# Group B's query/key columns projected ahead of group A's queries, squares of x behind the key/value stage, head norms of keys and queries apart

## The chip, the cores and the metric

The kernel runs on all 8 cores of one Trainium2 chip. Each core computes 128 rows of the output (one quarter of one of the two requests) and nothing is exchanged between cores. The time is that of the slowest core, in device microseconds.

## The reference, cut to what matters

```python
h = rms_norm(x, norm_attn_g)
proj = h @ w_in                       # columns: qa 512 | ka 128 | va 128 | qb 512 | kb 512 | vb 512
qa = rope_2d_axial(rms_norm(qa, q_norm_g), s)      # per head of 64
ka = rope_2d_axial(rms_norm(ka, k_norm_g), s)
ya = global_gqa_attention(qa, ka, va)              # group A: 8 heads, 2 key heads, all 512 tokens
yb = neighbourhood_attention(qb, kb, vb, nat_rel_bias, rows)   # group B: 8 heads, clamped window
y = concatenate([rms_norm(ya, out_norm_a_g), rms_norm(yb, out_norm_b_g)])
x = x + y @ w_out
u = square(relu(rms_norm(x, norm_mlp_g) @ w_up))   # 1024 -> 4096
return rms_norm(x + u @ w_down, final_norm_g)
```

All is float32, with a relative accuracy that one pass of the fast matmul type does not give.

## The kernel before

Every product is made of three matmuls: each operand is held as a high part (`w_hi`, `x_hi`, type fp32r) and the rest (`w_lo`, `x_lo`), and high x high, high x low and low x high are summed in PSUM. The weights come as 96 pieces of 128 x 1024 (512 KB). For each piece ScalarE (ACT) makes the high part by a cast (L855), and VectorE (DVE) the low part by a subtraction, `w_lo = w_raw - w_hi` (L1064); both inputs of that subtraction lie in SBUF. For the pieces in `LO_ON_POOL` GpSimd (POOL) makes it (L1375). TensorE (PE) waits for the high part before the first two passes and for the low part before the third (`passes`, L576 and L580), or for both (`three`, L536 to L538). `hi_split`, `lo_dve`, `lo_pool` and `w_used` count pieces; there are 8 slots for high parts and 13 (later 27) for raw and low ones.

There is no scheduler. Each engine executes its own list, written out by hand, in order, and the lists meet at semaphores. The projection runs in four stages, each over the 8 blocks of 128 rows of `w_in`:

- KV (pieces 0 to 7, `IN_KV`): keys and values of group A for 4 token tiles. A piece here is 769 columns wide: x transposed, 256 weight columns and the norm's gain. ACT makes `x_hi` (L869), DVE `x_lo` (L1078).
- QA (4 pieces of two row blocks each): queries of group A, 24 matmuls of 512 columns.
- QK (8 pieces): queries of group B and keys of two tiles, 72 matmuls.
- V (4 pieces of two row blocks, `values_in`): values of group B, 48 matmuls, between which the attention of group B begins.

The row norm of x is applied behind the projection. ACT squares the raw x (`square_x`, L863), DVE adds the eight squares in seven additions (`add_squares`, L1074, both inputs in SBUF), PE sums over the rows by eight small matmuls with ones (L595), ACT takes the root (`x_rms`), DVE the reciprocal (`rstd`). ACT then moves the projections out of PSUM with that factor: `pj_q` (L883), `pj_kv` (L885) and, for group B, `qkb` (L903), which PE turns by 12 transposes (`turn`, L605) before the first scores of group B. The heads of group A have a norm of their own: squares into `rt` (L889, L890), sums `hss` (L1096), roots `hrms`, reciprocals `hr`, and then on DVE the rotation with `tab_q` and `tab_k`, which POOL computes from the DMA'd `tables` (L1367, L1368) as soon as these have landed.

SP issues all DMAs in one order: the KV, QA and first QK pieces, `tables`, the other QK pieces, `ident`, V pieces with the bias between them, then w_out and the MLP's weights. A piece whose slot was used before waits for `w_used`, and the pieces that reuse the slots of x also for `x_sq_ready`.

Behind the projection come the attention (`scores`, `turn_probs`, `values_b`, `values_a`), w_out (`out_b`, `out_product`) and the MLP (`up`, `down`), some 92 us in which PE works piece by piece.

Of the kernel before, what the change touches and what calls it, by code (L numbers as in the profile page):

```python
# [208 lines left out]
def encoder_program(nc, xkv_in, x_in, w_in, bias_c, final_gain, w_out, w_up, w_down, tables_c,  # L209
                    ident_c, y_out):  # L210
    with ExitStack() as ctx:
# [268 lines left out]
        def _(sp):  # L480
            def load_piece(n):
# [6 lines left out]
                dst, src = w_raw[:, SLOT[n], 0:X_ROW] if n < IN_QA else raw(n), piece(n)  # L488
# [16 lines left out]

# [27 lines left out]
        def _(pe):  # L533
# [155 lines left out]
            pe.wait_ge(prep_lo, PREP_KB0 + 1)
            scores(0)  # L690
            values_in(4)
            scores(1)
            values_in(5)
# [154 lines left out]
        def _(act):  # L848
# [38 lines left out]
            split(IN_QK + 3)  # L887
            act.wait_ge(pj_ready, 1 + TILES)
# [544 lines left out]
```

## Time and profile before

| | us |
|---|---|
| median of 3 runs (195.9 to 196.55) | 196.05 |
| the profiled execution | 196.24 |
| its span, on core 0, the slowest | 194.5 |
| spans of the other cores | 193.1 to 194.1 |
| PE busy | 181.9 (94%) |
| DVE busy | 152.8 (79%) |
| ACT busy | 146.6 (75%) |
| POOL busy | 12.3 (6%) |

The span goes from the first to the last instruction of the slowest core; the execution lies 1.7 us around it. A busy share is an average: PE is at 94%, but its missing 6% lie in the first 32 us, in two short places of the attention and in the last 5 us. In a timeline a row starts with the time from the span's start, then the duration. Consecutive matmuls overlap: a matmul of 512 columns is shown with 0.39 us, but the next one starts 0.23 us after it.

### The profile page before, as it was taken

Reading aid. Unit: us, or ns where it says so; the run is one execution under the profiler, and the core shown is the slowest. Engines: PE = TensorE matmul, PEld = TensorE weight load, DVE = VectorE, ACT = ScalarE, POOL = GpSimd, SP = SyncE. Lnnn points to the kernel's source line nnn. Section 1 sums busy time; section 2 is a strip of 40 time slices with the busy share of each in tenths; the row PEclk is TensorE's granted clock in tenths of the full one; section 3 lists DMA queues with packets and bytes.
Section 4 is the critical chain, followed back from the end, with each engine's and each line's share of the span. In section 5 each row is a group of like instructions: output and inputs, shape, how many; then the busy total and the mean of one; then the engine's idle time right before and its main releaser. Section 6 shows DMA issues by size and latency. Waiting matters only on the chain.

```text
span 194.5 us, 2737 instructions; the slowest of 8 cores (193.1 to 194.5 us)
## 1 busy us (share of the span) xinstructions
PE 181.9 (94%) x980; PEld 150.7 (78%) x980; DVE 152.8 (79%) x208; ACT 146.6 (75%) x231; POOL 12.3 (6%) x13
## 2 busy tenths in 40 slices
PE   7679689999999999999999999999999999999980
PEld 7679358778868788988687888888888888888880
DVE  0469694699793989718999999999969999599521
ACT  3778564987829896989369999998789777996112
POOL 0000001400000000067000000000000000000130
PEclk9999999999999999999999999999999999999997
DMA  5999999999999999307999999999999999991003
GB/s 134 265 314 251 324 333 282 339 284 312 332 342 301 297 305 410 143 0 175 309 270 336 340 292 334 321 349 329 295 322 322 372 319 320 325 350 53 0 3 108
DMA packets 16158, 52.56 MB, mean 270 GB/s; under 512 B 1680, under 2 KB 2064, under 8 KB 16144
## 3 DMA queue, kind: packets, MB, share of 16 engines
q1 hardware_dynamic: 16144, 52.38, 84.7%
q8 instruction: 8, 0.13, 0.3%
q14 instruction: 6, 0.05, 0.1%
HBM read 51.85 MB, written 0.52 MB: 269 GB/s over the span
## 4 chain that ended last, share of the span: by engine, by line
PE 69%; DVE 9%; DMA 8%; ACT 7%; issue 3%; SPq 2%; ACTq 0%; DVEq 0%
PE ps L536 18%; PE ps L538 17%; PE ps L537 17%; DMA w_raw<-w_in 8%; DVE w_lo L1064 5%; PE ps L576 5%; PE ps L662 3%; PE ps L580 3%; ACT w_hi L855 2%; SPq L491 2%; PE ps L792 2%; PE ps L637 2%; DVE x_sq L1074 1%; ACT probs L933 1%; PE ps L605 1%
## 5 line engine op out<-in xcount | busy, mean ns | idle before, releaser
L1064 DVE TENSOR_TENSOR w_lo<-w_raw,w_hi 128x1024 fp32r<-128x1024 f32 (+1 forms) x63 | 70.1, 1145 | 7.5 <-ACT w_hi L855 6.8
L855 ACT CAST w_hi<-w_raw 128x1024 fp32r<-128x1024 f32 (+1 forms) x66 | 62.2, 980 | 9.3 <-DMA w_raw<-w_in 5.6
L1064 DVE TENSOR_TENSOR late_lo<-late_raw,w_hi 128x1024 fp32r<-128x1024 f32 x24 | 28.0, 1222 | 4.3 <-ACT w_hi L855 4.2
L536 PE MATMUL ps<-w_hi,uT_hi 128*128 128x512 f32 (+1 forms) x72 | 26.7, 371 | 0.0
L538 PE MATMUL ps<-w_hi,uT_lo 128*128 128x512 f32 (+1 forms) x72 | 26.4, 367 | 0.0
L855 ACT CAST w_hi<-late_raw 128x1024 fp32r<-128x1024 f32 x24 | 24.2, 1056 | 2.4 <-PE ps L538 2.4
L536 PE MATMUL ps<-w_hi,x1T_hi 128*128 128x512 f32 x64 | 25.4, 397 | 0.0
L538 PE MATMUL ps<-w_hi,x1T_lo 128*128 128x512 f32 x64 | 25.0, 390 | 0.0
L537 PE MATMUL ps<-w_lo,x1T_hi 128*128 128x512 f32 x42 | 16.4, 390 | 0.0
L537 PE MATMUL ps<-late_lo,uT_hi 128*128 128x512 f32 (+1 forms) x44 | 15.9, 362 | 0.0
L538 PEld LDWEIGHTS ps<-w_hi,uT_lo 128*128 128x128 f32 x72 | 13.5, 188 | 2.4
L536 PEld LDWEIGHTS ps<-w_hi,uT_hi 128*128 128x128 f32 x72 | 13.5, 188 | 2.3
L536 PEld LDWEIGHTS ps<-w_hi,x1T_hi 128*128 128x128 f32 x64 | 12.0, 188 | 2.9 <-DVE w_lo L1064 0.3
L538 PEld LDWEIGHTS ps<-w_hi,x1T_lo 128*128 128x128 f32 x64 | 12.0, 188 | 2.6
L1078 DVE SCALAR_TENSOR_TENSOR x_lo<-w_raw,x_hi 128x512 fp32r<-128x512 f32 x8 | 6.0, 751 | 9.4 <-ACT x_hi L869 9.4
L580 PE MATMUL ps<-w_lo,x_hi 128*128 128x512 f32 x32 | 10.4, 406 | 1.4 <-DVE w_lo L1064 1.2
L576 PE MATMUL ps<-w_hi,x_hi 128*128 128x512 f32 x32 | 10.2, 401 | 1.2 <-ACT w_hi L855 1.1
L537 PE MATMUL ps<-w_lo,uT_hi 128*128 128x512 f32 (+1 forms) x28 | 10.5, 374 | 0.0
L1375 POOL TENSOR_TENSOR w_lo<-w_raw,w_hi 128x1024 fp32r<-128x1024 f32 x3 | 7.1, 2406 | 47.9 <-ACT w_hi L855 47.9
L576 PE MATMUL ps<-w_hi,x_lo 128*128 128x512 f32 x32 | 9.9, 392 | 0.0
L869 ACT ACTIVATE x_hi<-w_raw 128x512 fp32r<-128x512 f32 x8 | 5.7, 718 | 5.1 <-DMA w_raw<-xkv 5.1
L580 PEld LDWEIGHTS ps<-w_lo,x_hi 128*128 128x128 f32 x32 | 5.9, 188 | 4.4 <-DVE w_lo L1064 3.3
(147 smaller groups left out, 334.0 us busy)
## 6 DMA issues: line engine op xcount, KB each, us to landing
w_raw<-w_up SPq DMA_DIRECT2D x21, 512.0 KB, 16.2
late_raw<-w_down SPq DMA_DIRECT2D x19, 512.0 KB, 14.7
w_raw<-w_in SPq DMA_DIRECT2D x16, 512.0 KB, 16.9
w_raw<-w_down SPq DMA_DIRECT2D x13, 512.0 KB, 17.5
w_raw<-w_out SPq DMA_DIRECT2D x8, 512.0 KB, 17.8
w_raw<-xkv SPq DMA_DIRECT2D x8, 384.5 KB, 9.6
early_raw<-w_up SPq DMA_DIRECT2D x6, 512.0 KB, 12.8
late_raw<-w_up SPq DMA_DIRECT2D x5, 512.0 KB, 10.7
```

The source lines that it names most:

```text
L491: sp.dma_start(dst, src).then_inc(landed(n)[0], 16)
L536: nc.tensor.matmul(out, a_hi, b_hi, start=first, stop=False, skip_group_check=shared)
L537: nc.tensor.matmul(out, a_hi, b_lo, start=False, stop=False, skip_group_check=shared)
L538: return nc.tensor.matmul(out, a_lo, b_hi, start=False, stop=last, skip_group_check=shared)
L576: nc.tensor.matmul(ps[bank][:, :], x[:, k, tok(t)], hi(n)[:, c0:c0 + BANK], start=first and x is x_hi, stop=False)
L580: mm = nc.tensor.matmul(ps[bank][:, :], x_hi[:, k, tok(t)], lo(n)[:, c0:c0 + BANK], start=False, stop=last)
L662: mm = nc.tensor.matmul(ps[Y_BANKS[GRP_A]][:, h * HD:(h + 1) * HD], turned[:, b % T_SLOTS, tok(t)], pj_kv[:, v0:v0 + HD], start=(t == 0), ...
L855: nc.scalar.copy(hi(n), raw(n)).then_inc(hi_split, 1)
L869: nc.scalar.mul(x_hi[:, k, :], x_raw(k), x_gain(k)).then_inc(x_hi_ready, 1)
L1064: nc.vector.tensor_tensor(lo(n), raw(n), hi(n).bitcast(F32), ALU.subtract).then_inc(lo_dve, 1)
L1078: nc.vector.scalar_tensor_tensor(x_lo[:, k, :], x_raw(k), x_gain(k), x_hi[:, k, :].bitcast(F32), ALU.mult, ALU.subtract).then_inc(x_lo_rea ...
L1375: nc.gpsimd.tensor_tensor(lo(n), raw(n), hi(n).bitcast(F32), ALU.subtract).then_inc(lo_pool, 1)
```

## The change

The load order becomes KV, QK (first four pieces), `tables`, QK (other four), `ident`, QA, bias, V. PE's stages follow it: KV, QK, QA, V. The small matmuls over the squares stand ahead of the sixth QK piece, and the 12 transposes of `qkb` in the middle of QA. ACT makes no squares in the KV stage; they stand in pairs behind the first four QK pieces, and DVE's seven additions behind the second to the fourth piece. The norms of group A's heads are done for the keys first and for the queries later. The attention's order is redrawn: `scores(0)` stands behind one row block of V, the scores' banks alternate, `out_b(0)` stands ahead of `values_a(3)`, and two more low parts of w_out (OUT + 1, OUT + 3) are made by POOL.

```diff
-LO_ON_POOL = [OUT + 5, OUT + 6, OUT + 7]
+LO_ON_POOL = [OUT + i for i in (1, 3, 5, 6, 7)]
...
-PAIR_BANKS = (0, 1, 0, 0, 1, 0, 1, 0)
+PAIR_BANKS = (1, 0, 1, 0, 0, 1, 0, 1)
...
             for k in range(DT):
-                if k == 1:
+                if k == 5:
                     pe.wait_ge(x_sq_sum, 7)
...
+            for k in range(DT):
+                mm = passes(IN_QA + k // 2, k, ((QA_BANK, 0, k % 2 * QA_COLS),), k == 0, k == DT - 1)
+                if k % 2:
+                    mm.then_inc(w_used, 1)
+                if k == 3:
+                    pe.wait_ge(ident_landed, 16)
+                    pe.wait_ge(qkb_ready, 3)
+                    turn(PREP_QB, lambda j: qkb[:, 0, j * P:(j + 1) * P])
...
             values_in(0)
+            pe.wait_ge(prep_lo, PREP_KB0 + 1)
+            scores(0)
             values_in(1)
-            pe.wait_ge(ident_landed, 16)
-            pe.wait_ge(qkb_ready, 3)
-            turn(PREP_QB, lambda j: qkb[:, 0, j * P:(j + 1) * P])
...
+            out_b(0)
             values_a(3)
-            out_b(0)
...
                 split(IN_KV + k)
-                if k:
-                    square_x(k - 1)
-            split(IN_QA)
-            square_x(DT - 1)
-            splits(IN_QA + 1, IN_QK + 2)
+            for i in range(4):
+                split(IN_QK + i)
+                square_x(2 * i)
+                square_x(2 * i + 1)
+            splits(IN_QK + 4, IN_QK + 6)
             act.wait_ge(x_ms_ready, 1)
...
-                if k in (3, 5, 7):
-                    add_squares(k - 3, k - 2, (x_sq_ready, k - 1))
-            split(IN_QA)
+            splits(IN_QK, IN_QK + 2)
+            add_squares(0, 1, (x_sq_ready, 2))
+            add_squares(2, 3, (x_sq_ready, 4))
+            split(IN_QK + 2)
+            add_squares(4, 5, (x_sq_ready, 6))
+            add_squares(0, 2, (x_sq_sum, 2))
+            split(IN_QK + 3)
             add_squares(6, 7, (x_sq_ready, DT))
-            add_squares(0, 2, (x_sq_sum, 2))
-            split(IN_QA + 1)
-            add_squares(4, 6, (x_sq_sum, 4))
-            split(IN_QA + 2)
+            add_squares(4, 6, (x_sq_sum, 5))
             add_squares(0, 4, (x_sq_sum, 6))
-            splits(IN_QA + 3, IN_QK + 2)
+            splits(IN_QK + 4, IN_QK + 6)
```

**DVE, behind the KV stage.** `w_lo` are the subtractions of a weight piece, `x_sq` the additions of squares. Before, the pieces are those of QA (after three additions that stand inside the KV stage):

```order
L1064 TENSOR_TENSOR w_lo<-w_raw,w_hi 128x1024
L1074 TENSOR_TENSOR x_sq<-x_sq 128x512 x2
L1064 TENSOR_TENSOR w_lo<-w_raw,w_hi 128x1024
L1074 TENSOR_TENSOR x_sq<-x_sq 128x512
L1064 TENSOR_TENSOR w_lo<-w_raw,w_hi 128x1024
L1074 TENSOR_TENSOR x_sq<-x_sq 128x512
L1064 TENSOR_TENSOR w_lo<-w_raw,w_hi 128x1024 x3
L1092 RECIPROCAL rstd<-x_rms 128x4
```

Now the pieces are those of QK:

```order
L1069 TENSOR_TENSOR w_lo<-w_raw,w_hi 128x1024 x2
L1079 TENSOR_TENSOR x_sq<-x_sq 128x512 x2
L1069 TENSOR_TENSOR w_lo<-w_raw,w_hi 128x1024
L1079 TENSOR_TENSOR x_sq<-x_sq 128x512 x2
L1069 TENSOR_TENSOR w_lo<-w_raw,w_hi 128x1024
L1079 TENSOR_TENSOR x_sq<-x_sq 128x512 x3
L1069 TENSOR_TENSOR w_lo<-w_raw,w_hi 128x1024 x2
L1098 RECIPROCAL rstd<-x_rms 128x4
```

All seven additions stand here now, and all of them ahead of the fifth piece's low part.

**ACT, from the root of x's squares to `qkb`.** The casts are those of pieces of `w_in`, `pj` and `qkb` come out of PSUM. Before:

```order
L877 ACTIVATE x_rms<-ps,eps 128x4
L855 CAST w_hi<-w_raw 128x1024
L883 ACTIVATE pj<-ps,rstd 128x512
L885 ACTIVATE pj<-ps,rstd 128x256 x4
L855 CAST w_hi<-w_raw 128x1024
L889 ACTIVATE rt<-pj 128x512
L890 ACTIVATE rt<-pj 128x512
L855 CAST w_hi<-w_raw 128x1024
L895 ACTIVATE hrms<-hss,eps 128x16
L855 CAST w_hi<-w_raw 128x1024 x5
L899 ACT_TABLE_LOAD
L899 ACTIVATE table_load<-eps 128x1
```

Now:

```order
L877 ACTIVATE x_rms<-ps,eps 128x4
L855 CAST w_hi<-w_raw 128x1024
L884 ACTIVATE pj<-ps,rstd 128x256 x4
L855 CAST w_hi<-w_raw 128x1024
L888 ACTIVATE rt<-pj 128x512
L855 CAST w_hi<-w_raw 128x1024 x2
L894 ACTIVATE hrms<-hss,eps 128x8
L855 CAST w_hi<-w_raw 128x1024 x2
L901 ACTIVATE qkb<-ps,rstd 128x512 x3
```

Before, eight casts and a table load stood between `x_rms` and `qkb`; now six casts do, and the table load comes later.

**SP, the head of the load queue.** `w_raw<-w_in` with 128x2x512 is QA or V, with 128x1024 QK. Before:

```order
L491 DMA w_raw<-xkv 128x769 x8
L491 DMA w_raw<-w_in 128x2x512 x4
L491 DMA w_raw<-w_in 128x1024 x4
L499 DMA tables<-tables_c 128x784
L491 DMA w_raw<-w_in 128x1024 x4
L502 DMA ident<-ident_c 128x128
```

Now:

```order
L491 DMA w_raw<-xkv 128x769 x8
L491 DMA w_raw<-w_in 128x1024 x4
L495 DMA tables<-tables_c 128x784
L491 DMA w_raw<-w_in 128x1024 x4
L498 DMA ident<-ident_c 128x128
L491 DMA w_raw<-w_in 128x2x512 x4
```

`tables` stood behind eight pieces of w_in, and stands now behind four.

## Rows read from the trace of the kernel before

**Rows 1.** The page: busy time of the two busiest engines.
```profile
PE 181.9 (94%) x980; PEld 150.7 (78%) x980; DVE 152.8 (79%) x208; ACT 146.6 (75%) x231; POOL 12.3 (6%) x13
```

**Rows 2.** Busy time by stretch, core 0; the first line names the columns.
```profile
core 0: us, PE busy (x) PEld busy (x) DVE busy (x) ACT busy (x) POOL busy (x), PEclk, DMA share, GB/s
...
20.00:31.50 11.50, 9.01 (x36) 6.01 (x35) 9.40 (x10) 6.72 (x7) 0.00 (x0) 1.00 1.01 327
31.50:47.20 15.70, 15.62 (x73) 12.57 (x72) 12.04 (x13) 12.81 (x19) 2.69 (x2) 1.00 0.99 299
...
96.00:120.00 24.00, 24.00 (x112) 19.44 (x111) 23.50 (x33) 22.23 (x34) 0.00 (x0) 1.00 0.99 315
```

**Rows 3.** Timeline of PE, core 0: start, duration, operation, [idle before and releaser].
```profile
21.28 0.50 PE L576 MATMUL ps<-w_hi,x_hi 128*128 128x512 f32 x1 [1.10 <-ACT w_hi L855]
...
22.54 0.50 PE L580 MATMUL ps<-w_lo,x_hi 128*128 128x512 f32 x1 [0.53 <-DVE w_lo L1064]
...
24.88 0.50 PE L580 MATMUL ps<-w_lo,x_hi 128*128 128x512 f32 x1 [0.68 <-DVE w_lo L1064]
...
31.48 0.95 PE L595 MATMUL ps<-ones,x_sq 128*128 128x1 f32 x8
32.28 0.93 PE L576 MATMUL ps<-w_hi,x_hi 128*128 128x512 f32 x3
...
47.17 0.39 PE L536 MATMUL ps<-w_hi,x_hi 128*128 128x512 f32 x1
47.40 0.39 PE L537 MATMUL ps<-w_lo,x_hi 128*128 128x512 f32 x1
...
49.89 1.47 PE L605 MATMUL ps<-ident,qkb 128*128 128x128 f32 x12
```

**Rows 4.** Timeline of PE, core 0, the only waits behind 47 us.
```profile
76.06 1.25 PE L637 MATMUL ps<-ident,probs 128*128 128x128 f32 x8 [0.21 <-ACT turned L945]
...
94.59 0.44 PE L769 MATMUL ps<-ident,x 128*128 128x128 f32 x2 [0.31 <-DVE x L1282]
```

**Rows 5.** Timeline of ACT, core 0.
```profile
20.18 1.04 ACT L855 CAST w_hi<-w_raw 128x1024 fp32r<-128x1024 f32 x1 [1.38 <-DMA w_raw<-w_in]
21.13 0.63 ACT L863 ACTIVATE x_sq<-w_raw 128x512 f32<-128x512 f32 x1
21.67 1.03 ACT L855 CAST w_hi<-w_raw 128x1024 fp32r<-128x1024 f32 x1
...
25.27 1.05 ACT L855 CAST w_hi<-w_raw 128x1024 fp32r<-128x1024 f32 x1 [0.28 <-DMA w_raw<-w_in]
26.50 1.05 ACT L855 CAST w_hi<-w_raw 128x1024 fp32r<-128x1024 f32 x1 [0.18 <-DMA w_raw<-w_in]
...
32.46 0.26 ACT L877 ACTIVATE x_rms<-ps,eps 128x4 f32<-128x4 f32 x1 [2.54 <-PE ps L595]
...
34.14 1.57 ACT L885 ACTIVATE pj<-ps,rstd 128x256 f32<-128x256 f32 x4
...
47.37 1.85 ACT L903 ACTIVATE qkb<-ps,rstd 128x512 f32<-128x512 f32 x3 [0.45 <-PE ps L580]
```

**Rows 6.** Timeline of DVE, core 0.
```profile
21.26 1.23 DVE L1064 TENSOR_TENSOR w_lo<-w_raw,w_hi 128x1024 fp32r<-128x1024 f32 x1 [1.56 <-ACT w_hi L855]
22.40 1.29 DVE L1074 TENSOR_TENSOR x_sq<-x_sq 128x512 f32<-128x512 f32 x2
...
33.70 1.37 DVE L1064 TENSOR_TENSOR w_lo<-w_raw,w_hi 128x1024 fp32r<-128x1024 f32 x1 [0.76 <-ACT w_hi L855]
...
89.60 2.73 DVE L1064 TENSOR_TENSOR w_lo<-w_raw,w_hi 128x1024 fp32r<-128x1024 f32 x1 [0.33 <-ACT w_hi L855]
```

**Rows 7.** Timeline of POOL, core 0.
```profile
33.52 0.46 POOL L1367 TENSOR_TENSOR tab_q<-tables 128x128 f32<-128x128 f32 x1 [32.54 <-DMA tables<-tables_c]
33.94 2.27 POOL L1368 TENSOR_TENSOR tab_k<-tables 128x512 f32<-128x512 f32 x1
84.11 7.14 POOL L1375 TENSOR_TENSOR w_lo<-w_raw,w_hi 128x1024 fp32r<-128x1024 f32 x3 [47.90 <-ACT w_hi L855]
```

**Rows 8.** Timeline of POOL, core 7.
```profile
32.30 1.29 POOL L1368 TENSOR_TENSOR tab_k<-tables 128x512 f32<-128x512 f32 x1
```

**Rows 9.** Timeline of DVE, core 7.
```profile
32.38 2.29 DVE L1064 TENSOR_TENSOR w_lo<-w_raw,w_hi 128x1024 fp32r<-128x1024 f32 x1 [0.76 <-ACT w_hi L855]
```

More of the change, by code:

```diff
@@ L487, in load_piece @@
                     sp.wait_ge(x_sq_ready, SLOT[n] + 1)
[L488 removed]
+                dst, src = w_raw[:, SLOT[n], 0:X_ROW] if n < IN_QK else raw(n), piece(n)
                 if len(src.shape) == 3:
@@ L606, in turn @@
                 mm.then_inc(prep_turned, 1)
+            for k in range(DT):
[6 more added lines that the diff above has]
+                    turn(PREP_QB, lambda j: qkb[:, 0, j * P:(j + 1) * P])
+                    for prep in (PREP_KB0, PREP_KB1):
+                        turn(prep, lambda j: qkb[:, 1 + j % 2, (2 * (prep - PREP_KB0) + j // 2) * P:
+                                                 (2 * (prep - PREP_KB0) + j // 2 + 1) * P])
             def operands(i, half):
@@ L679, in _ @@
             values_in(0)
+            pe.wait_ge(prep_lo, PREP_KB0 + 1)
+            scores(0)
             values_in(1)
-            pe.wait_ge(ident_landed, 16)
-            pe.wait_ge(qkb_ready, 3)
-            turn(PREP_QB, lambda j: qkb[:, 0, j * P:(j + 1) * P])
-            for prep in (PREP_KB0, PREP_KB1):
-                turn(prep, lambda j: qkb[:, 1 + j % 2, (2 * (prep - PREP_KB0) + j // 2) * P:
-                                         (2 * (prep - PREP_KB0) + j // 2 + 1) * P])
+            pe.wait_ge(pj_ready, TILES + 1)
+            scores(1)
             values_in(2)
             values_in(3)
[L689 to L693, printed above, removed]
             pe.wait_ge(prep_lo, PREP_KB1 + 1)
@@ L697, in _ @@
             turn_probs(0)
-            values_in(6)
+            values_in(4)
             pe.wait_ge(max_ready, 4)
+            scores(3)
+            turn_probs(1)
+            values_in(5)
+            pe.wait_ge(max_ready, 6)
             pe.wait_ge(queries_turned, 1)
@@ L703, in _ @@
             turn(PREP_KA, lambda j: pj_kv[:, j * KV:j * KV + KVH * HD])
-            turn_probs(1)
+            values_in(6)
+            turn_probs(2)
             values_in(7)
-            pe.wait_ge(max_ready, 6)
-            scores(3)
+            pe.wait_ge(max_ready, 8)
             pe.wait_ge(prep_lo, PREP_KA + 1)
             scores(4)
-            turn_probs(2)
+            turn_probs(3)
             values_b(0)
-            pe.wait_ge(max_ready, 8)
+            values_b(1)
             scores(5)
-            turn_probs(3)
-            values_b(1)
             turn_probs(4)
@@ L886, in _, with root_heads @@
                               rstd[:, t:t + 1]).then_inc(pj_ready, 1)
[L887 to L889 removed]
+            split(IN_QK + 7)
+            act.wait_ge(pj_ready, TILES)
             nc.scalar.activation(rt[:, 0, AH * HD:].rearrange("p (t h d) -> p t h d", h=KVH, d=HD), key_part(pj_kv),
                                  ACT.Square).then_inc(head_sq_ready, 1)
[L892 to L901 removed]
+            splits(IN_QA, IN_QA + 2)
+            def root_heads(part, cols):
+                act.wait_ge(hss_ready, part)
+                nc.scalar.activation(hrms[:, cols], hss[:, cols], ACT.Sqrt, bias=eps[:, 0:1],
+                                     scale=1.0 / HD).then_inc(hrms_ready, 1)
+            root_heads(1, slice(AH, AH + TILES * KVH))
+            splits(IN_QA + 2, IN_V)
+            act.wait_ge(w_used, IN_QA)
             for i, (bank, t) in enumerate(((QB_BANK, 0), (KB_BANKS[0], 0), (KB_BANKS[1], 1))):
@@ L917, in _ @@
                 prep_high(prep, kbT_hi[:, 2 * i:2 * i + 2, :].rearrange("p j k -> p (j k)"))
-                if i == 0:
-                    split(IN_V + 3)
+            split(IN_V + 1)
+            act.wait_ge(w_used, IN_V)
+            nc.scalar.mul(pj_q, ps[QA_BANK][:, :], rstd[:, 0:1]).then_inc(pj_ready, 1)
+            act.wait_ge(pj_ready, 1 + TILES)
+            nc.scalar.activation(rt[:, 0, 0:AH * HD], pj_q, ACT.Square).then_inc(head_sq_ready, 1)
+            split(IN_V + 2)
+            root_heads(2, slice(0, AH))
+            nc.scalar.activation(table_load[:, 1:2], eps[:, :], ACT.Exp)
             def exponent(unit):
@@ L970, in _ @@
             prep_high(PREP_KA, kT_hi[:, :])
+            exponents(3)
+            keep_turned(2)
             split(OUT)
@@ L973, in _ @@
             nc.scalar.mul(vb[:, 0, :], ps[VB_BANKS[0]][:, :], rstd[:, 0:1]).then_inc(vb_ready, 1)
-            exponents(3)
-            keep_turned(2)
             exponents(4)
```

106 lines of the change are left out of this document (51 added, 55 removed).

## Prediction, made before the changed kernel ran

> **What bounds the kernel now.** I read the page first: PE is busy for 181.9 of 194.5 us [rows 1], so only what moves PE's own stream counts. Then the busy time by stretch [rows 2]: from 96 to 120 us PE is busy for 24.00 of 24.00 us (it goes on so through the MLP), so a shift made earlier is carried to the end unchanged. Between 20 and 31.5 us it is busy for 9.01 of 11.50. The timeline of PE says why [rows 3]: it starts QA at 21.28, after 1.10 us for the first cast, and then waits for low parts from DVE, up to 22.54 and 24.88, and shorter ones. A matmul of 512 columns takes a step of 0.23 us (47.17 to 47.40). From 21.28 to the transposes of `qkb` at 49.89 are 28.6 us; 108 matmuls (24 QA, 72 QK, 12 V) are 24.6 and the small matmuls 0.8 (31.48 to 32.28), which leaves 3.2 us lost. Behind that only two waits are left, 0.21 and 0.31 us as shown [rows 4], with the restart behind each some 0.3 and 0.4. So the prize is 3.2 us in the projection and 0.7 later.
>
> **The KV stage** loses eight squares on ACT, 0.54 us each (21.13 to 21.67) [rows 5]. On the slowest core this buys nothing: QA's first cast waited for its DMA until 20.18, not for ACT [rows 5], and the first QK piece has the same place and size in the queue. PE starts at 21.28 as before.
>
> **QK first, by its own durations.** Steps: a cast on ACT 0.95 (20.18 to 21.13), a square 0.54, a low part on DVE 1.14 (21.26 to 22.40), an addition 0.60 to 0.65 (two in 1.29) [rows 5, 6]. A QK piece takes PE 9 x 0.23 = 2.05 us, 1.37 of it before the low part is wanted. ACT: casts start at 20.18, 22.2, 24.2, 26.3, 28.3, with two squares between them. DVE: low parts of pieces 1 and 2 end at 22.4 and 24.4, two additions 25.6, piece 3 26.8, two additions 28.0, piece 4 29.1, three additions 31.1 (two of them wait for the one just before), piece 5 32.2. PE wants the fourth low part at 28.9 and gets it at 29.2, and the fifth at 31.4 and gets it at 32.3: 1.2 us lost with two restarts. The small matmuls then start at 33.1.
>
> **From there to `qkb`.** Before, `x_rms` began 0.98 us behind the start of the small matmuls (31.48, 32.46) [rows 3, 5]; so at 34.1 now. ACT's list to the end of `qkb` is x_rms 0.2, six casts 5.7, four `pj_kv` 1.45, one square 0.5, a root 0.2 and `qkb` 1.85 (durations of [rows 5]): 9.9 us, end 44.0. PE has 0.8 + three QK pieces 6.15 + two QA pieces 2.75 and small restarts, and stands at 43.0. So the moved transposes bring a wait of 1.0 us for ACT. What is queued behind it on PE are two QA pieces, the whole V stage and all scores. They start at 44.0; adding the 24 matmuls that now come behind them (5.5, and 0.2 for restarts) makes 49.7, against 49.89 before. The finer interleaving (more changes of kind on PE, about 0.1 us each) eats that 0.2. By these terms alone the projection is **a draw**: 1.2 + 1.0 us in two new waits and the restarts stand for the 3.2 before.
>
> **The term that decides: `tables`.** `tables` now follows four pieces of w_in, not eight. Its landing before is seen where POOL starts, 33.52 [rows 7]; now it takes the place of the fifth piece, which was cast at 26.50 as it landed, one position behind 25.27 [rows 5]. With 392 KB for 512 it lands at about 26.3 to 27. POOL has two operations on it, 0.4 and 1.29 us when undisturbed [rows 7, 8]. How these stand to DVE is in the rows: on core 7 `tab_k` started at 32.30, DVE's low part at 32.38 took 2.29 us and not 1.23 [rows 6, 8, 9]: it ended 1.08 us behind POOL's end at 33.59. On core 0 DVE had started first (33.70) and took 1.37, and POOL's `tab_k`, 33.94, took 2.27 [rows 6, 7]. The same at 89.60: the low part took 2.73 us while POOL made its third one (84.11 + 7.14 = 91.25) [rows 6, 7]. So a DVE operation with two inputs in SBUF and a POOL operation do not run together; who comes second waits. Before, the tables fell into a stretch in which DVE had been idle (0.76 us ahead of the operation at 33.70 [rows 6]), and PE had its low parts in stock: 15.62 of 15.70 busy [rows 2]. Now they fall between 26 and 31 us, where DVE is the late engine and works without a pause at `x_sq` and `w_lo`, all with two SBUF inputs. Bounds: below nothing it cannot be, since POOL gives DVE nothing; 0 if POOL never gets its turn between DVE's operations before the fifth low part; 0.4 + 1.29 = 1.7 if both do. I take **1.7**: two of the three additions wait for their predecessor's semaphore, so DVE lets go twice, and on five of the eight cores (2, 4, 5, 6, 7, all with `tab_k` in 1.29 us like [rows 8]) POOL was not held up at all, while on three (0, 1, 3, like [rows 7]) it was the one to wait. The fifth low part then ends at 33.9, the small matmuls start at 34.8, and x_rms, ACT's list, `qkb` and PE follow 1.7 later, since none of them has a reserve.
>
> The Trainium skill, in "SBUF — State Buffer", section "Who interferes with whom", calls it one port pair that DVE and GpSimd lock for a whole instruction, and says that a VectorE `tensor_tensor` is concerned only with both inputs in SBUF. By that the whole 1.7 is due; by the largest stretch of this stage that a row shows, 2.29 - 1.23 = 1.06 on one operation, it would be 1.1, and the sum 0.6 lower (the first is what I take above, from the durations in rows 7 and 8).
>
> **The attention and w_out.** The new order ahead of `turn_probs(8)`: two low parts fewer on DVE (2 x 1.14) and ACT's exponents further ahead, so the wait at 76.06 should go: 0.3 us gained [rows 4]. At 94.59 PE waited for DVE, which was behind the 2.73 us operation [rows 4, 6]; ACT reaches the last casts of w_out about 0.3 us earlier relative to PE, so some 0.3 of 0.4 goes too. The two new POOL operations, 2.4 us each, overlap mostly DVE operations that read PSUM; their price is 0 to 1 us on a DVE that has reserve there, so I take 0. `out_b(0)` ahead of `values_a(3)` releases the MLP's loads 1.8 us earlier, which only adds reserve. Gain 0.6 us, bounds 0 and 0.7.
>
> **DMA issue.** Pieces that reuse x's slots now wait for squares until 21.7 and later. At that time the queue holds three pieces and the tables, some 6 us at one piece in 1.2 to 2.5 us [rows 5], so it doesn't run dry; cost 0.
>
> **The sum.** Against the profiled execution: 196.24 + 0 (projection) + 1.7 (tables) - 0.6 = 197.3. That execution lay 0.2 above the median of the runs, so I predict **197.1 us**. Less than 0.3%, 0.6 us, can't be told from no change: 195.5 to 196.6 is "the same".
>
> **The rivals.**
> 1. *The tables are harmless.* POOL waits until DVE has a real pause, behind the fifth low part, or PE finds its low parts anyway. For it: on three of eight cores POOL was the one to wait. Against: on the other five DVE was. Then 196.05 + 0 - 0.6 = 195.4; half of it gives 196.3. Chance 0.25: 0.12 faster, 0.13 the same.
> 2. *QK first fills PE better than I add up.* This is the change's evident aim: 2.05 us of PE work per piece against 1.14 + 0.6 on DVE. If the casts and additions keep ahead and ACT reaches `qkb` in time, both new waits (2.2 us) go, and the time is 196.05 - 0.6 - 2.2 = 193.3 without a price for the tables and 195.0 with all of it. For it: DVE has 0.3 us of reserve per piece. Against: seven additions are 4.3 us in four pieces' time. It decides at the fifth low part: by 31.4 us. Chance 0.15: 0.10 faster, 0.05 the same.
> 3. *ACT's list to `qkb` is longer.* If its casts of QA wait for their DMA, or its root for `hss` behind the blocked DVE, by 1 us, each us adds one: 198.1. For it: six of ACT's casts before waited for DMA in this part, like those in [rows 5]. Against: the four QA pieces have had 1.2 to 2.5 us each since 26.5. Chance 0.1, slower.
> Forecast as told: 0.5, of it 0.45 slower and 0.05 the same, for sizes that are off by half a us.
>
> Range: from rival 1 at 195.3 to rival 3 at 198.2. Faster 0.22, the same 0.23, slower 0.55. The likeliest case alone is 196.6 to 197.8.
>
> **What would show it.** In the changed kernel's timeline: POOL's `tab_q` near 27 us; a DVE `w_lo` or `x_sq` of 1.9 to 2.4 us (or POOL's `tab_k` above 2.2) before 31 us; PE waiting for `w_lo` 2 us before the fourth QK piece's third pass and 0.8 before the fifth's; the small matmuls at 34.8 (33.1 in rival 1, 32.0 in rival 2); the transposes of `qkb` waiting 1.0 us for ACT and starting at 45.7 (44.0, 43.0); no wait at `turn_probs(8)`. I am wrong if `tab_k` runs while no DVE operation is stretched, or if PE shows no wait for `w_lo`.

## The result, and the profile after

The changed kernel takes **197.34 us** (median; 197.28 to 197.65), the kernel before 196.29 us in the same comparison: a ratio of **1.0059, 95% interval [1.0035, 1.0082]**. It is slower by 0.6%, about 1.15 us. The second comparison, `e0_after` below, gives 1.0063. The forecast was 197.1 us.

The page of the changed kernel, busy time and then the granted clock in 40 slices:

```profile
PE 184.4 (94%) x980; PEld 153.7 (79%) x980; DVE 152.4 (78%) x208; ACT 147.5 (75%) x232; POOL 17.4 (9%) x15
...
PEclk9999998599999999999999999999999999999997
```

Against [rows 1] PE has the same 980 records and no less time. The clock shows a dip in the eighth and ninth slice, which I come to below; it is on the slowest core, 5. I read core 0 first, since its clock is undisturbed and [rows 2, 3] are of core 0.

The timeline of DVE on core 0 (start, us busy, engine, line, operation, output from inputs, count, and in brackets the idle time before and what ended it):

```profile
23.65 1.29 DVE L1079 TENSOR_TENSOR x_sq<-x_sq 128x512 f32<-128x512 f32 x2
24.86 1.49 DVE L1069 TENSOR_TENSOR w_lo<-w_raw,w_hi 128x1024 fp32r<-128x1024 f32 x1
26.27 2.38 DVE L1079 TENSOR_TENSOR x_sq<-x_sq 128x512 f32<-128x512 f32 x2
28.57 1.21 DVE L1069 TENSOR_TENSOR w_lo<-w_raw,w_hi 128x1024 fp32r<-128x1024 f32 x1
29.71 2.13 DVE L1079 TENSOR_TENSOR x_sq<-x_sq 128x512 f32<-128x512 f32 x3
```

and of POOL on core 0:

```profile
24.69 0.57 POOL L1386 TENSOR_TENSOR tab_q<-tables 128x128 f32<-128x128 f32 x1 [23.72 <-DMA tables<-tables_c]
25.23 2.27 POOL L1387 TENSOR_TENSOR tab_k<-tables 128x512 f32<-128x512 f32 x1
```

The tables landed about 2 us earlier than I had placed them, and POOL's two operations run from 24.69 to 27.50, in the middle of DVE's unbroken work. The low part at 24.86 takes 1.49 us for 1.22, the two additions at 26.27 take 2.38 for the 1.29 of the pair at 23.65: 0.27 + 1.09 = **1.36 us lost by DVE**. POOL's `tab_k` takes 2.27 for 1.28, so both gave way to the other in turn.

The timeline of PE on core 0, where it begins QK, where it waits, and the first transposes of `x1`:

```profile
20.54 0.96 PE L574 MATMUL ps<-w_hi,x_hi 128*128 128x512 f32 x3 [0.38 <-ACT w_hi L855]
...
26.40 0.96 PE L578 MATMUL ps<-w_lo,x_hi 128*128 128x512 f32 x3
...
29.84 0.96 PE L578 MATMUL ps<-w_lo,x_hi 128*128 128x512 f32 x3 [1.10 <-DVE w_lo L1069]
...
33.03 0.97 PE L578 MATMUL ps<-w_lo,x_hi 128*128 128x512 f32 x3 [0.84 <-DVE w_lo L1069]
33.84 0.95 PE L587 MATMUL ps<-ones,x_sq 128*128 128x1 f32 x8
...
44.80 1.50 PE L597 MATMUL ps<-ident,qkb 128*128 128x128 f32 x12 [0.78 <-ACT qkb L901]
...
95.03 0.44 PE L769 MATMUL ps<-ident,x 128*128 128x128 f32 x2 [0.26 <-DVE x L1301]
```

Four waits answer to those of [rows 3, 4]: for the fourth low part (28.57 + 1.21), for the fifth, for `qkb`, and the one for `x1` that was there before. One more is too short for a bracket: the third low part ends at 24.86 + 1.49 = 26.35, and PE takes it at 26.40, about 0.3 us late. The wait at `turn_probs(8)` is gone.

**A way to read all kernels alike.** When the first QK (or, in the old order, QA) matmul starts depends on when its piece lands: 19.1 to 21.3 us, different on every core and in every execution, and not in step with the change: the median over the cores is 20.4 before, 19.7 in e3 and e11, which have the old KV stage too, and 19.6 to 20.1 in the changed kernel and all others. So I take distances, not times: A from that matmul to the small matmuls (`ones`, `x_sq`), B from there to the transposes of `qkb`, C from there to the first transposes of `x1`. Behind those PE needs 94.2 to 94.3 us in every kernel. On core 0 the changed kernel has A = 33.84 - 20.54 = 13.30, B = 10.96, C = 50.23; before, from [rows 3, 4], 10.20, 18.41 and 44.70. Each is the median over the eight cores of the profiled execution in this table; "traces" is A + B + C less the 73.25 of before, "timed" the ratio times 195.5 us.

| kernel | A | B | C | traces, us | ratio timed | timed, us |
|---|---|---|---|---|---|---|
| before | 10.15 | 18.40 | 44.70 | | | |
| after | 13.3 | 10.97 | 50.2 | +1.2 | 1.0059 [1.0035, 1.0082] | +1.15 |
| e1_tables_late | 11.9 | 10.98 | 50.2 | -0.15 | 0.9961 [0.9942, 0.9979] | -0.76 |
| e2_pool_waits | 11.85 | 10.97 | 50.2 | -0.2 | 0.9983 [0.9966, 1.0] | -0.33 |
| e3_before_tables_early | 11.2 | 18.40 | 44.7 | +1.05 | 1.004 [1.002, 1.0059] | +0.78 |
| e4b_tab_k_twice | 14.65 | 10.97 | 50.2 | +2.6 | 1.0167 [1.0135, 1.0199] | +3.27 |
| e5_squares_in_kv | 11.3 | 10.97 | 50.2 | -0.75 | 0.996 [0.994, 0.998] | -0.78 |
| e6_late_and_kv | 10.4 | 10.98 | 50.2 | -1.65 | 0.9941 [0.992, 0.9962] | -1.15 |
| e7_qkb_early | 10.4 | 10.07 | 51.9 | -0.9 | 0.9971 [0.9945, 0.9996] | -0.57 |
| e8_pool3 | 11.9 | 10.97 | 51.3 | +0.95 | 1.0051 [1.0027, 1.0074] | +1.00 |
| e11_before_pool5 | 10.4 | 18.40 | 44.0 | -0.5 | 0.9968 [0.9952, 0.9983] | -0.63 |
| e10_low_parts_first | 10.4 | 10.05 | 49.9 | -2.9 | 0.9864 [0.9842, 0.9886] | -2.66 |

Before, 24 QA and 12 V matmuls stood ahead of the transposes of `qkb`, now 12 QA and none of V. The 24 matmuls that moved behind them (12 QA, 12 V) are 24 x 0.2275 = 5.46 us. With them moved back the changed kernel's sum falls apart into A + B + 5.46 = 29.7 against 28.55 before, **+1.2 us in the projection**, and C - 5.46 = 44.75 against 44.70, **nothing in the attention and w_out**.

### The profile page after: what moved, and what is told of

The parts are those of the page before. It is cut to its first block, busy times and chain, and to the rows that moved or that the text cites. A ratio compares the mean times of both kernels' runs of the same rounds, so it can differ in the third digit from the quotient of the medians.

```text
span 195.5 us, 2741 instructions; the slowest of 8 cores (194.2 to 195.5 us)
## 1 busy us (share of the span) xinstructions
PE 184.4 (94%) x980; PEld 153.7 (79%) x980; DVE 152.4 (78%) x208; ACT 147.5 (75%) x232; POOL 17.4 (9%) x15
## 4 chain that ended last, share of the span: by engine, by line
PE 77%; DVE 8%; DMA 6%; ACT 3%; SPq 2%; issue 1%; ACTq 0%; DVEq 0%
PE ps L534 18%; PE ps L536 18%; PE ps L535 18%; DMA w_raw<-w_in 6%; PE ps L574 5%; DVE w_lo L1069 4%; PE ps L667 4%; PE ps L642 3%; PE ps L578 3%; DVE x_sq L1079 3%; SPq L491 2%; PE ps L792 2%; PE ps L654 2%; PE ps L624 2%; PE ps L597 1%
## 5 line engine op out<-in xcount | busy, mean ns | idle before, releaser
L1069 DVE TENSOR_TENSOR w_lo<-w_raw,w_hi 128x1024 fp32r<-128x1024 f32 (+1 forms) x61 | 67.8, 1142 | 6.1 <-ACT w_hi L855 5.4
L1394 POOL TENSOR_TENSOR w_lo<-w_raw,w_hi 128x1024 fp32r<-128x1024 f32 x5 | 11.9, 2405 | 51.6 <-ACT w_hi L855 51.6
L578 PE MATMUL ps<-w_lo,x_hi 128*128 128x512 f32 x32 | 11.0, 427 | 1.9 <-DVE w_lo L1069 1.9
L574 PE MATMUL ps<-w_hi,x_hi 128*128 128x512 f32 x32 | 11.2, 436 | 0.0
L574 PE MATMUL ps<-w_hi,x_lo 128*128 128x512 f32 x32 | 10.5, 413 | 0.0
L1403 POOL TENSOR_TENSOR u<-x,out_gain 128x512 f32<-128x512 f32 (+1 forms) x2 | 2.1, 1032 | 94.1 <-DVE x L1353 94.1
```

What stands on the lines that cost most here:

```text
L574: nc.tensor.matmul(ps[bank][:, :], x[:, k, tok(t)], hi(n)[:, c0:c0 + BANK], start=first and x is x_hi, stop=False)
L578: mm = nc.tensor.matmul(ps[bank][:, :], x_hi[:, k, tok(t)], lo(n)[:, c0:c0 + BANK], start=False, stop=last)
L1069: nc.vector.tensor_tensor(lo(n), raw(n), hi(n).bitcast(F32), ALU.subtract).then_inc(lo_dve, 1)
L1394: nc.gpsimd.tensor_tensor(lo(n), raw(n), hi(n).bitcast(F32), ALU.subtract).then_inc(lo_pool, 1)
```

## The experiments

**The tables' place in the queue.** Theory: `tab_q` and `tab_k` hold up DVE in the stretch in which PE waits for low parts. Rival: the tables are harmless, and the four positions they take from QK's pieces, or QK first by itself, cost the time. `e1_tables_late`:

```diff
-            for n in range(IN_KV, IN_QK + 4):
+            for n in range(IN_KV, IN_QA):
                 load_piece(n)
             sp.dma_start(tables[:, :], tables_c).then_inc(tables_landed, 16)
-            for n in range(IN_QK + 4, IN_QA):
-                load_piece(n)
```

> The changed kernel with the DMA of tables moved back behind the eighth QK piece (the place in bytes that it had before the change); nothing else. Port theory (POOL's two operations on tables hold up DVE's chain of w_lo and x_sq): DVE has no stretched operation before 31 us, the fifth QK piece's low part comes 1.4 to 1.7 us earlier, the small matmuls start at about 32.3 on core 0 instead of 33.8, time about 195.8 (ratio to before 0.997 to 1.000). Rival (QK first is itself too slow, by the seven additions and ACT's list to qkb, and POOL costs nothing that matters): time stays at 197.0 to 197.5, ratio 1.005.

`e2_pool_waits` keeps the queue as the change has it and lets only POOL wait until DVE is through:

```diff
             pool.wait_ge(tables_landed, 16)
+            pool.wait_ge(rstd_ready, 1)
```

> The changed kernel in which POOL waits for rstd before its two operations on tables; the load order stays that of the change. It separates POOL's operations from the DMA's place. Port theory: the same gain as with the tables loaded late, 195.8 to 196.1, as DVE is idle for part of the stretch behind rstd. If the place of the DMA itself were the cause (the fifth and later pieces land later by 392 KB), nothing changes: 197.3.

DVE on core 0 of `e1_tables_late`, the same stretch:

```profile
24.73 1.29 DVE L1077 TENSOR_TENSOR x_sq<-x_sq 128x512 f32<-128x512 f32 x2
25.93 1.22 DVE L1067 TENSOR_TENSOR w_lo<-w_raw,w_hi 128x1024 fp32r<-128x1024 f32 x1
27.07 2.14 DVE L1077 TENSOR_TENSOR x_sq<-x_sq 128x512 f32<-128x512 f32 x3
29.12 2.35 DVE L1067 TENSOR_TENSOR w_lo<-w_raw,w_hi 128x1024 fp32r<-128x1024 f32 x2
```

Nothing is stretched, and PE on the same core has one wait for low parts left:

```profile
30.40 0.97 PE L576 MATMUL ps<-w_lo,x_hi 128*128 128x512 f32 x3 [0.83 <-DVE w_lo L1067]
31.20 0.95 PE L585 MATMUL ps<-ones,x_sq 128*128 128x1 f32 x8
42.18 1.50 PE L595 MATMUL ps<-ident,qkb 128*128 128x128 f32 x12 [0.76 <-ACT qkb L899]
```

A falls from 13.3 to 11.9 by either edit, so it is POOL's work at that moment and not the queue's order. The two ratios, 0.9961 and 0.9983, overlap; against the changed kernel's 1.0059 and 1.0063 they are 0.8 to 1.0%, or 1.5 to 2.0 us, where A gives 1.4. The rival that had the tables harmless falls. For the missing 0.1 to 0.6 us there is a candidate that no run tests: the slowest core of the changed kernel in its profiled execution is one whose clock fell (below), and the median over cores leaves that out.

**The same edit in the kernel before.** `e3_before_tables_early`:

```diff
+            sp.dma_start(tables[:, :], tables_c).then_inc(tables_landed, 16)
             for n in range(IN_QK, IN_QK + 4):
                 load_piece(n)
-            sp.dma_start(tables[:, :], tables_c).then_inc(tables_landed, 16)
```

> The kernel before with the DMA of tables moved ahead by four pieces, behind the four QA pieces, nothing else. There DVE is the late engine too (additions between QA's low parts). Port theory: up to 1.4 to 1.7 us more ahead of QK, partly made up since PE has 0.9 us less work per piece than DVE there: 197.0 to 197.9, ratio 1.004 to 1.008. If the port costs only in the new order: ratio 1.000.

The tables alone make the old kernel slower by 0.4%. Core 7, DVE and then PE:

```profile
24.13 0.94 DVE L1074 TENSOR_TENSOR x_sq<-x_sq 128x512 f32<-128x512 f32 x1
25.00 3.45 DVE L1064 TENSOR_TENSOR w_lo<-w_raw,w_hi 128x1024 fp32r<-128x1024 f32 x2
```

```profile
27.36 0.50 PE L580 MATMUL ps<-w_lo,x_hi 128*128 128x512 f32 x1 [1.43 <-DVE w_lo L1064]
```

Two low parts take 3.45 us and not 2.35, and PE waits 1.43. The price is lower than in the changed kernel (A +1.05, against +1.4) and differs by core (A is 10.37 on core 0, 11.52 on core 3). That QA's part holds fewer additions, so that DVE has some reserve there, would explain it; no run tests this.

**The dose.** The changed kernel once more, and beside it one with `tab_k` made twice on POOL (the same values, twice):

> The changed kernel itself again, as a measure beside the three others of this group. By its first measurement 1.0059 of before, 1.003 to 1.008.

```diff
-                dve.wait_ge(tabs_ready, 2)
+                dve.wait_ge(tabs_ready, 3)
...
             nc.gpsimd.tensor_tensor(tab_k[:, :, :, :], rope, over(qkg[:, 2:4, :], 2, TILES), ALU.mult).then_inc(
                 tabs_ready, 1)
+            pool.wait_ge(tabs_ready, 2)
+            nc.gpsimd.tensor_tensor(tab_k[:, :, :, :], rope, over(qkg[:, 2:4, :], 2, TILES), ALU.mult).then_inc(
+                tabs_ready, 1)
```

> The changed kernel with POOL's tab_k computed a second time behind the first, so a dose more of the suspected cause: 1.29 us more on POOL. Port theory: DVE's chain loses 1.0 to 1.3 us more before the fifth low part, and the time is 0.5 to 0.7% above the changed kernel's. Rival (DVE has reserve, what counts is QK first itself): within 0.2% of the changed kernel.

`e0_after`: 196.83 us, 1.0063 [1.0037, 1.0089]. The double one: 198.59 us, 1.0167; that is 1.0% above, about 2.0 us, and more than the 0.5 to 0.7% that I had written down. In the traces it is 1.4 us. DVE on core 0:

```profile
25.31 2.66 DVE L1079 TENSOR_TENSOR x_sq<-x_sq 128x512 f32<-128x512 f32 x2
27.89 2.29 DVE L1069 TENSOR_TENSOR w_lo<-w_raw,w_hi 128x1024 fp32r<-128x1024 f32 x1
```

The second `tab_k` (27.50, 1.60 us on POOL) costs DVE 2.29 - 1.22 = 1.07 us more, as expected, and A is 14.4 to 14.5 on cores 3, 5, 6 and 7, 1.1 above the changed kernel's median. On the other four it is 14.8 to 15.0, and those are the cores on which PE's clock fell. Windows of core 0 and then of core 6 (busy time and count of PE, PEld, DVE, ACT, POOL; the granted clock; DMA share; GB/s):

```profile
31.00:34.50 3.50, 3.50 (x10) 2.59 (x10) 3.47 (x4) 0.00 (x0) 0.00 (x0) 0.52 0.93 311
```

```profile
31.00:34.50 3.50, 2.64 (x11) 1.87 (x12) 3.43 (x5) 0.00 (x0) 0.00 (x0) 1.00 0.99 328
```

Both cores had just waited the same time for the fourth low part:

```profile
30.23 1.07 PE L578 MATMUL ps<-w_lo,x_hi 128*128 128x512 f32 x3 [2.45 <-DVE w_lo L1069]
```

```profile
30.93 0.96 PE L578 MATMUL ps<-w_lo,x_hi 128*128 128x512 f32 x3 [2.46 <-DVE w_lo L1069]
```

On core 0 the clock then stands at 0.52, the lower of the two levels, 1.2 GHz; on core 6 at 1.00. So DVE's loss grows with the dose as expected, and four cores (0, 1, 2, 4) pay a second price, by the clock. On 0, 2 and 4 it fell behind a wait of 2.45 us, on core 1 behind two of 1.24 and 1.94 us. Core 1 pays most (B is 12.79 us there, 10.97 on the others) and ends last, with a span of 197.5 us against 195.2 to 196.2.

**The squares.** `e5_squares_in_kv` puts ACT's squares and three of DVE's additions back into the KV stage, with the tables where the change has them:

```diff
                 split(IN_KV + k)
-            splits(IN_QK, IN_QK + 2)
-            add_squares(0, 1, (x_sq_ready, 2))
-            add_squares(2, 3, (x_sq_ready, 4))
-            split(IN_QK + 2)
-            add_squares(4, 5, (x_sq_ready, 6))
+                if k in (3, 5, 7):
+                    add_squares(k - 3, k - 2, (x_sq_ready, k - 1))
+            split(IN_QK)
+            add_squares(6, 7, (x_sq_ready, DT))
+            split(IN_QK + 1)
```

> The changed kernel with the squares of x back in the KV stage on ACT, and three of the seven additions back there on DVE, one each behind the first four QK low parts; tables still early. ACT's casts of QK come up to 3.2 us earlier and DVE has only four additions behind the KV stage. Port theory with the chain as I told it: DVE now has 1.8 us more reserve, which takes up POOL's 1.4 to 1.7: the waits for low parts go and the small matmuls come at 31.5 to 32; time like the tables-late kernel or better, 0.995 to 0.998 of before. Rival (POOL blocks whatever the reserve): 1.004 or more.

On core 0, DVE and PE:

```profile
25.04 1.49 DVE L1069 TENSOR_TENSOR w_lo<-w_raw,w_hi 128x1024 fp32r<-128x1024 f32 x1
26.45 1.79 DVE L1079 TENSOR_TENSOR x_sq<-x_sq 128x512 f32<-128x512 f32 x1
```

```profile
30.22 0.95 PE L587 MATMUL ps<-ones,x_sq 128*128 128x1 f32 x8
41.19 1.50 PE L597 MATMUL ps<-ident,qkb 128*128 128x128 f32 x12 [0.78 <-ACT qkb L901]
```

DVE loses about the same, 1.37 us (1.49 for 1.22, 1.79 for the 0.69 of one addition), and on this core A is 10.38, what it is without the collision: the loss falls into reserve. On the other cores A is 10.9 to 12.0, and here it is the load that counts. Core 7, ACT and then PE:

```profile
28.00 1.05 ACT L855 CAST w_hi<-w_raw 128x1024 fp32r<-128x1024 f32 x1 [3.19 <-DMA w_raw<-w_in]
```

```profile
29.11 0.98 PE L574 MATMUL ps<-w_hi,x_hi 128*128 128x512 f32 x3 [0.24 <-ACT w_hi L855]
```

With ACT's casts no longer late, the fifth QK piece, which stands behind the tables in the queue, is waited for: its cast waits 1.55 to 3.19 us for the DMA on the eight cores, and on core 0 it starts at 26.67, in e6 (tables late) at 25.66. PE waits 0.24 to 0.68 us for a high part on cores 2, 4, 5, 6 and 7 (on 2 and 6 that of the third piece), and for a low part only on 2 and 3, 0.23 and 0.16 us. So this run does not show how much of the collision a reserve on DVE covers on those cores. Both corrections together are `e6_late_and_kv`:

> Tables late and squares (with three additions) back in the KV stage, both at once, on the changed kernel; ACT's list to qkb as in the change. If both remedies work on the same thing, DVE's lateness before the fifth low part, the second adds little: 0.993 to 0.997 of before, and the transposes of qkb still wait 0.9 us for ACT. If they are independent, the gains of each over the changed kernel (1.0 and 1.0%) add up: 0.986.

193.93 us, 0.9941: A is 10.4, the waits for low parts are gone, and only the 0.77 us for `qkb` is left in the projection. So the squares behind the KV stage (ACT's between the casts and three more additions on DVE, which no run separates) cost 11.9 - 10.4 = 1.5 us of A, and the collision 1.4 on top.

**The wait for `qkb`.** `e7_qkb_early` is e6 with the eviction of `qkb` ahead of the casts of the last two QA pieces on ACT:

```diff
             root_heads(1, slice(AH, AH + TILES * KVH))
-            splits(IN_QA + 2, IN_V)
             act.wait_ge(w_used, IN_QA)
...
                 nc.scalar.mul(qkb[:, i, :], ps[bank][:, :], rstd[:, t:t + 1]).then_inc(qkb_ready, 1)
+            splits(IN_QA + 2, IN_V)
```

> Three edits on the changed kernel: tables late, squares and three additions back in the KV stage, and ACT moves qkb out of PSUM ahead of the casts of the last two QA pieces instead of behind them. If ACT's list to qkb is what the transposes wait for (1.0 us by my sum), that wait goes (1.9 us less list ahead of qkb), and the waits for low parts too: 0.988 to 0.992 of before. If the list doesn't matter, it is no better than the tables-late kernel, 0.996.

It missed: 194.75 us, 0.9971, where 0.988 to 0.992 was expected. Its ratio can't be told from e6's; in the traces it is 0.7 to 0.8 us behind e6: B falls by 0.9, C grows by 1.7. PE and DVE on core 0:

```profile
46.59 0.47 PE L532 MATMUL ps<-w_hi,x_hi 128*128 128x512 f32 x1 [1.85 <-DVE w_lo L1067]
```

```profile
43.09 0.68 DVE L1131 TENSOR_TENSOR rt<-pj,tab_k 128x512 f32<-128x512 f32 x1
43.69 0.89 DVE L1135 TENSOR_TENSOR rt<-pj,tab_k 128x128 f32<-128x128 f32 x4
44.62 0.69 DVE L1152 TENSOR_TENSOR pj<-rt 128x512 f32<-128x512 f32 x1
45.23 1.22 DVE L1067 TENSOR_TENSOR w_lo<-w_raw,w_hi 128x1024 fp32r<-128x1024 f32 x1
```

V's first low part stands behind `rotate_keys` and `add_key_parts` on DVE, 2.14 us of work that nobody needs yet. In e6 that low part started 13.87 us behind the small matmuls (30.16 to 44.03) and PE lost 0.2 us. Here it is 14.72 us (30.51 to 45.23), since ACT's casts of the last two QA pieces now come behind `qkb`, and PE comes 0.9 us earlier: with the 0.2 of e6 that is about the 1.85 us. `e10_low_parts_first` is e7 with this put right:

```diff
             splits(IN_QA + 2, IN_V)
-            rotate_keys()
-            add_key_parts()
             split(IN_V)
...
-            split(IN_V + 2)
-            head_factors(2, *QUERY_COLS)
...
             row_maxes(0)
+            rotate_keys()
+            add_key_parts()
+            split(IN_V + 2)
+            head_factors(2, *QUERY_COLS)
+            row_maxes(1)
             scale_queries()
             rotate_queries()
-            row_maxes(1)
             add_query_parts()
-            split(IN_V + 3)
             row_maxes(2)
+            split(IN_V + 3)
```

On ACT the root of the query heads and the load of the exponent's table also go ahead of the cast of `IN_V + 2`.

> The kernel with qkb early (tables late, squares in KV) still waits 1.85 us for DVE ahead of V, whose low part stands behind the rotation of the keys. Here DVE makes V's first low part and the low parts of group B's operands first, the rotation of the keys goes behind the first row maxima, and ACT's root of the query heads and its table load go ahead of a cast. If that wait was all that took the gain of qkb early back, it goes and the time falls by up to 1.8 us: 0.986 to 0.990 of before. If the wait moves on (to the row maxima or the turned queries), 0.993 to 0.997.

192.88 us, **0.9864 [0.9842, 0.9886]**: 1.4% faster than before and 1.9% than the changed kernel. DVE on core 0 makes the low part of V's first piece at 42.59 now, and the window from 42 to 60 us has no gap on PE:

```profile
42.59 1.23 DVE L1067 TENSOR_TENSOR w_lo<-w_raw,w_hi 128x1024 fp32r<-128x1024 f32 x1 [0.33 <-ACT w_hi L853]
```

```profile
42.00:60.00 18.00, 18.00 (x102) 13.89 (x101) 16.75 (x40) 14.33 (x33) 0.00 (x0) 1.00 0.99 324
```

**The attention.** `e8_pool3` is e1 with POOL making three low parts of w_out instead of five, so that the new order of the attention is seen by itself:

```diff
-LO_ON_POOL = [OUT + i for i in (1, 3, 5, 6, 7)]
+LO_ON_POOL = [OUT + 5, OUT + 6, OUT + 7]
```

> The tables-late kernel with the low parts of w_out's second and fourth piece back on DVE (POOL has three pieces, as before the change). My sum gave the two fewer low parts on DVE a share of 0.6 us. If they carry it, this is 0.2 to 0.3% above the tables-late kernel (0.998 to 0.999 of before) and PE waits again at turn_probs(8) or at the first transposes of x1. If DVE has reserve there, it is the same as tables late, 0.996.

This missed by far: 1.0051, 0.9% above e1. A wait that I had called gone is back, and longer. PE on core 0:

```profile
76.19 1.25 PE L640 MATMUL ps<-ident,probs 128*128 128x128 f32 x8 [0.75 <-ACT turned L947]
```

It was 0.21 before the change [rows 4]. C is 51.3 against 50.2. The windows from 60 to 80 us, core 0 of e1 and then of e8:

```profile
60.00:80.00 20.00, 20.00 (x159) 17.21 (x157) 14.96 (x25) 17.11 (x39) 4.81 (x2) 1.00 0.96 308
```

```profile
60.00:80.00 20.00, 19.25 (x148) 16.13 (x146) 15.96 (x22) 15.59 (x35) 0.00 (x0) 1.00 0.97 322
```

`e11_before_pool5` is the counterpart, the old kernel with POOL's five pieces:

```diff
-LO_ON_POOL = [OUT + 5, OUT + 6, OUT + 7]
+LO_ON_POOL = [OUT + i for i in (1, 3, 5, 6, 7)]
```

> The kernel before with one part of the change alone: POOL makes the low parts of five pieces of w_out instead of three (its second and fourth as well). Order of all engines as before. If the low parts were the only thing behind the wait of 0.21 us for the turned probabilities at 76.06 us and DVE's lateness at the first transposes of x1, this alone brings what I had booked for the new attention order, 0.3 to 0.6 us, a ratio of 0.997 to 0.9985. If POOL's share only pays for what the new order of the attention costs (without it the changed order waited 0.75 us at that place), it gains here no more than the 0.21 us of the wait and its restart: 0.998 to 0.9995, with no wait at the turned probabilities left. If two POOL operations of 2.4 us disturb DVE where it has no reserve, 1.001 to 1.004 and a new wait between 60 and 80 us.

194.98 us, 0.9968, the same on all cores: C is 44.0 for 44.7, and the window is full.

```profile
60.00:80.00 20.00, 20.00 (x168) 17.54 (x166) 16.56 (x31) 17.88 (x40) 4.81 (x2) 1.00 0.82 286
```

So the two parts of the change that lie here are opposite in sign: the two pieces on POOL gain 0.7 us in the old order and 1.1 in the new, and the new order alone costs 51.3 - 5.46 - 44.7 = 1.2. Together they are 0.

Where the new order loses is in the traces of e11 and e1, both with five pieces on POOL. The transposes of `qkb` and those of `y`, core 0 of e11 and then of e1:

```profile
48.22 1.47 PE L605 MATMUL ps<-ident,qkb 128*128 128x128 f32 x12
...
76.76 0.61 PE L736 MATMUL ps<-ident,y 128*128 128x128 f32 x4
```

```profile
42.18 1.50 PE L595 MATMUL ps<-ident,qkb 128*128 128x128 f32 x12 [0.76 <-ACT qkb L899]
...
76.88 0.61 PE L734 MATMUL ps<-ident,y 128*128 128x128 f32 x4
```

From the first to the second it is 28.54 us in e11 and 34.70 - 5.46 = 29.24 in e1: 0.7 us more, with no bracketed wait in either. From there to the transposes of `x1`, where `out_b(0)` was moved, it is only 0.1 more. What is left ahead of `y` is the finer interleaving of V with scores and turned probabilities: where the kind of operation changes, a step is 0.32 us and not 0.23 (47.68 to 48.00 in e1). That this accounts for all of the 0.7 is read from the rows and was not tested. The remaining 0.4 to 0.5 of the 1.2 is the longer wait at `turn_probs(8)`, which the two pieces on POOL take away.

## Why the prediction was right, and where it was not

The time and the sign held, and so did the mechanism of the term that decides: DVE's lead is eaten by POOL's work on the tables. Two terms were wrong in size, that one by 0.3 us and the attention by 0.6, and with the 0.2 by which the projection is cheaper than a draw their errors nearly cancel. That 197.1 lies within 0.3 us of 197.34 is partly luck.

- **KV stage, 0.** The first QK matmul waits for ACT's cast as it did, and starts when its piece has landed. Held; the change gains nothing visible there.
- **QK first by its durations.** Predicted without the tables: A = 33.1 - 21.28 = 11.8. `e1_tables_late` and `e8_pool3` measure 11.9. The cause was given as ACT's squares between the casts and DVE's additions between the low parts. e6 takes away all of the first and three of the second and has 10.4; it shows the two together and neither alone.
- **ACT's list to `qkb`.** Predicted B = 45.7 - 34.8 = 10.9 with a wait of 1.0; measured 10.97, the wait 0.78 by its row and 0.9 against a pass of PE without one (as the step from e7 to e6 shows, B 10.07 to 10.98). This step was the most exact.
- **"The projection is a draw" by these terms.** 11.9 + 10.97 + 5.46 = 28.3, against 28.55. Held within 0.25 us.
- **The term that decides, +1.7.** Sign and place held, the size was too large: A shows 1.4 us, DVE lost 1.36 on core 0, and my bounds were 0 and 1.7. POOL did get its turn twice between DVE's operations, but it waited itself for part of the time (`tab_k` 2.27 us for 1.28), so what DVE loses is less than POOL's whole 1.7. The landing was placed wrongly, at 26.3 to 27, where POOL starts at 24.7 (24.7 to 25.8 on the eight cores); this didn't matter, since DVE was at work without a pause there too. PE's waits were predicted at 2.0 and 0.8 and are 1.10 and 0.84, with some 0.3 at 26.40.
- **The attention and w_out, -0.6.** This step failed. C was to be 49.8 and is 50.2. I took 0.3 us for each of two waits. The wait at `turn_probs(8)` went, and that is worth 0.7 (e11), more than I took; the one for `x1` stayed (0.31 in [rows 4], 0.26 now). What eats the gain is the finer interleaving, for which I had booked 0.2 us in all: it is 0.7 behind the transposes of `qkb` alone. Nor did I see that the new order without POOL's two pieces would wait longer at `turn_probs(8)` than the old one, 0.75 us. I reckoned with the waits that were there and not with the one that the new order would open.
- **DMA issue, 0.** Held for PE. The cast of the sixth QK piece does wait for its DMA (1.00 us on core 0, 2.56 on core 7), but PE has the small matmuls to do and no wait for a high part. In e5, where the casts are earlier, the place of the tables in the queue does cost.

Sum by the traces: -0.2 + 1.4 in the projection, 0 behind, which is 1.2 us; timed, 1.15. The forecast's +1.1 was 0 + 1.7 - 0.6.

Of the rivals, the first (tables harmless) is refuted by e1, e2 and e3. The second (QK first fills PE better) was priced at 2.2 us of waits removed; e6 and e10 show that it is right of another program, in which the squares stay in the KV stage and the tables come later. The third (ACT's list longer) did not occur.

The Trainium skill, in "SBUF — State Buffer", section "Who interferes with whom", makes the shared port pair an exclusive lock, for which a VectorE instruction with two SBUF inputs contends with a GpSimd instruction that reads SBUF. The trace agrees on who is concerned: additions and low parts, both with two inputs in SBUF, are stretched, and so is `tab_k`. By that rule I had the full 1.7 us, and the measured 1.36 decides.

## What to carry to other kernels

When an engine works without a pause and the next one waits for it, look at what else becomes ready in that stretch: a load that lands earlier starts work on POOL that two-input operations on DVE pay for, 1.4 us here for one small load. A moved step should be priced by the reserve of the place it goes to, and where two edits fall into one stage they should be timed apart, since +1.2 and -1.1 us look like an edit that does nothing. A test that removes one delay can bring out another, as e5 did with the load behind the tables. After each wait that is removed, read which operation is next in the queue of the engine that PE then waits for: e7 lost there what e10 gained.

## What was not expected of the hardware

The clock granted to TensorE can fall after a short wait, and not on every core. In the changed kernel core 5 waited 1.94 us for a low part at 31.84 and then ran for 6.6 us at 0.51, 1.2 GHz (start:end and length, then busy times and counts as above):

```profile
28.00:32.80 4.80, 2.86 (x12) 1.98 (x11) 4.73 (x5) 1.04 (x1) 0.64 (x1) 0.96 1.03 316
32.80:39.40 6.60, 6.60 (x21) 5.52 (x20) 2.73 (x5) 4.85 (x9) 0.00 (x0) 0.51 0.83 255
39.40:46.00 6.60, 6.60 (x33) 5.41 (x32) 6.57 (x10) 6.03 (x9) 0.00 (x0) 1.00 1.01 313
```

In 6.60 us PE did 21 matmul records at the low clock and 33 behind it. At the transposes of `qkb` the loss is B = 12.83 us against 10.97 on the other cores; they had a wait for ACT there, which on core 5 is used up. The other cores waited twice, 1.10 to 1.38 us and then 0.82 to 0.85, some 2 us in all as well, and kept their clock. In the changed kernel's second profile (`e0_after`) core 4 had just such waits, 1.22 and 0.87 us, and its clock fell:

```profile
35.00:38.00 3.00, 3.00 (x9) 2.35 (x8) 1.69 (x2) 3.00 (x8) 0.00 (x0) 0.53 0.91 249
```

With `tab_k` twice it fell on four cores of eight, while core 6, after 2.46 us, kept 1.00. So the length of a single wait does not tell on which core the clock falls. Waits on PE can be worth more than their length, in some executions and on some cores, and the time of a kernel goes by its slowest core.
